# Attention rounds: VectorE's gate and weight work moved into the wait for the exponential, second head's query tiles in another order

### What is the reference?

```python
def _forgetting_attention(q, k, v, fg_logit, q_g, k_g):
    ...
    for blk in range(S // Q_BLOCK):      # 8 tiles of 128 queries
        q0 = blk * Q_BLOCK
        L = q0 + Q_BLOCK                 # tile j looks at 128*(j+1) keys
        s = jnp.einsum('bhqd,bhkd->bhqk', q[:, :, q0:L], k[:, :, :L],
                       preferred_element_type=jnp.float32) * scale
        s = s + F[:, :, q0:L, None] - F[:, :, None, :L]
        ...
        p = jax.nn.softmax(s, axis=-1)
        outs.append(jnp.einsum('bhqk,bhkd->bhqd', p.astype(v.dtype), v[:, :, :L]))

def _hgrn2(q, f_logit, i, lb):
    ...
    logf = jnp.logaddexp(jnp.log(lbf), jnp.log1p(-lbf) + jax.nn.log_sigmoid(z))
    kk = (1 - lbf) * jax.nn.sigmoid(-z)
    ...
        b = jnp.cumsum(gb, axis=2)
        ...
        new_state = (jnp.exp(b_last[:, :, 0, :])[..., None] * state
                     + jnp.einsum('bhsk,bhsv->bhkv', kb * jnp.exp(b_last - b), vb))
```

### What was edited?

Four things. (1) VectorE's extra work of the attention steps, which stood after the tile's own operations and so ahead of the next row maximum, is issued between a tile's row maximum and its reciprocal: the normalising of the previous HGRN head's output, the three weight splits (steps 2, 7, 12 in place of 0, 6, 11), and the gates. (2) The two gate multiplications are spread over steps 9 and 10, and the eight scans, all in step 12 before, come in three pieces in steps 11, 13 and 14. (3) The subtraction and the multiplication for kd_cols move from steps 13 and 15 to 15 and 16, and ScalarE's exponential between them from 14 to 15. (4) The second head's tiles are taken in the order 6, 7, 4, 5, 2, 3, 0, 1 in place of 0 to 7.

```diff
--- before.py
+++ after.py
@@ -484,6 +484,8 @@
         ATTN_TURN = 4
         T_ALL = 4 * KH + 1
 
+        Q_TILE = [*range(TT), 6, 7, 4, 5, 2, 3, 0, 1]
+
         def qk_tiles(a, n):
             return (stage, qk_f) if n == 0 else (k_stage, k_f)
 
@@ -907,7 +909,7 @@
 
             def scores(i, n):
 
-                e, j = n // TT, n % TT
+                e, j = n // TT, Q_TILE[n]
                 qt = slice(j * P, (j + 1) * P)
                 L = (j + 1) * P
                 if n == 0:
@@ -926,7 +928,7 @@
                 last.then_inc(t_S, 1)
 
             def turn_probs(i, n):
-                j = n % TT
+                j = Q_TILE[n]
                 pe.wait_ge(t_P, 2 * TT * i + n + 1)
                 if n == 0:
                     pe.wait_ge(a_vlo, i + 1)
@@ -938,7 +940,7 @@
                 last.then_inc(t_T, 1)
 
             def pv(i, g):
-                jg = 2 * (g % (TT // 2))
+                jg = Q_TILE[2 * g]
                 if g == 0:
                     pe.wait_ge(a_vlo, i + 1)
                     pe.wait_ge(g_mixed, i)
@@ -1446,7 +1448,7 @@
                     if n == 10:
                         act.wait_ge(g_gates, 4 * i + 1)
                         act.activation(f_cols[:, :], f_cols[:, :], ACT.Ln, bias=ln_floor[:, 0:1]).then_inc(g_ln, 1)
-                    if n == 14:
+                    if n == 15:
                         act.wait_ge(g_kd0, i + 1)
                         act.activation(kd_cols[:, :], kd_cols[:, :], ACT.Exp).then_inc(g_e, 1)
                 act.wait_ge(m_copied, 2 + 10 * i + 6)
@@ -1972,13 +1974,13 @@
                 mix_lo(4 + PER_I * i + pos, 0, pos % 2)
 
             def row_max(i, n):
-                L = (n % TT + 1) * P
+                L = (Q_TILE[n] + 1) * P
                 dve.wait_ge(t_S, 2 * TT * i + n + 1)
                 dve.tensor_reduce(neg_max[:, n % 2:n % 2 + 1], pair(2)[:, 0:L], AX_X, ALU.max, negate=True
                                   ).then_inc(t_max, 1)
 
             def scale_probs(i, n):
-                L = (n % TT + 1) * P
+                L = (Q_TILE[n] + 1) * P
                 dve.wait_ge(t_exp, 2 * TT * i + n + 1)
                 dve.reciprocal(row_inv[:, n % 2:n % 2 + 1], row_sum[:, n % 2:n % 2 + 1]).then_inc(t_inv, 1)
                 dve.wait_ge(t_inv, 2 * TT * i + n + 1)
@@ -1986,60 +1988,59 @@
                                   ALU.mult).then_inc(t_P, 1)
 
             def pT_lo_tile(i, n):
-                j = n % TT
+                j = Q_TILE[n]
                 half = lambda t: t[:, 0:j + 1, (n % 2) * P:(n % 2 + 1) * P]
                 dve.wait_ge(t_hi, 2 * TT * i + n + 1)
                 dve.tensor_tensor(half(pT_lo), pair(1)[:, 0:(j + 1) * P].rearrange("p (t k) -> p t k", k=P),
                                   half(pT_hi).bitcast(F32), ALU.subtract).then_inc(t_lo, 1)
 
             def out_group(i, g):
-                e, jg = g // (TT // 2), 2 * (g % (TT // 2))
+                e, jg = g // (TT // 2), Q_TILE[2 * g]
                 r = slice(HD * e, HD * e + HD)
                 dve.wait_ge(t_PV, TT * i + g + 1)
                 dve.tensor_copy(mixed[r, i, jg * P:(jg + 2) * P], ps[r, 3, g % 2, 0:2 * P]).then_inc(t_O, 1)
+
+            def gate_step(i, n):
+
+
+                if n == 9:
+                    dve.wait_ge(g_sig, 4 * i + 1)
+                    dve.tensor_scalar(f_cols[:, :], f_cols[:, :], one_less_lb[:, bass.ds(i, 1)],
+                                      lb[:, bass.ds(i, 1)], ALU.mult, ALU.add).then_inc(g_gates, 1)
+                if n == 10:
+                    dve.wait_ge(g_sig, 4 * i + 2)
+                    dve.tensor_scalar(kk[:, :], kk[:, :], one_less_lb[:, bass.ds(i, 1)], None, ALU.mult
+                                      ).then_inc(g_gates, 1)
+                if n in (11, 13, 14):
+                    dve.wait_ge(g_ln, i + 1)
+                    for t in {11: (0, 1, 2), 13: (3, 4, 5), 14: (6, 7)}[n]:
+                        ts = slice(t * P, (t + 1) * P)
+                        last = dve.tensor_tensor_scan(z_b[:, ts], ones[:, :], f_cols[:, ts], 0.0, ALU.mult, ALU.add)
+                    if n == 14:
+                        last.then_inc(g_b, 1)
+                if n == 15:
+                    dve.wait_ge(g_b, i + 1)
+                    bv = z_b[:, :].rearrange("p (t r) -> p t r", r=P)
+                    dve.tensor_tensor(kd_cols[:, :].rearrange("p (t r) -> p t r", r=P),
+                                      bv[:, :, P - 1:P].broadcast_to([P, TT, P]), bv, ALU.subtract).then_inc(g_kd0, 1)
 
             def attention(i, pending):
                 for n in range(2 * TT + 2):
                     if n < 2 * TT:
                         row_max(i, n)
-                    if n < 2 * TT:
+                        if n == 1 and pending:
+                            mix_hgrn_out(i)
+                        if n in (2, 7, 12):
+                            round_lo(i, {2: 1, 7: 2, 12: 3}[n])
+                        gate_step(i, n)
                         scale_probs(i, n)
                     if 1 <= n <= 2 * TT:
                         pT_lo_tile(i, n - 1)
                     if n == 0 and pending:
                         rms_inverse(hgrn_rms, i)
-                    if n == 1 and pending:
-                        mix_hgrn_out(i)
                     if n >= 3 and n % 2 == 1:
                         out_group(i, (n - 3) // 2)
-                    if n == 0:
-                        round_lo(i, 1)
-                    if n == 6:
-                        round_lo(i, 2)
-                    if n == 11:
-                        round_lo(i, 3)
-
-
-                    if n == 9:
-                        dve.wait_ge(g_sig, 4 * i + 1)
-                        dve.tensor_scalar(f_cols[:, :], f_cols[:, :], one_less_lb[:, bass.ds(i, 1)],
-                                          lb[:, bass.ds(i, 1)], ALU.mult, ALU.add).then_inc(g_gates, 1)
-                        dve.wait_ge(g_sig, 4 * i + 2)
-                        dve.tensor_scalar(kk[:, :], kk[:, :], one_less_lb[:, bass.ds(i, 1)], None, ALU.mult
-                                          ).then_inc(g_gates, 1)
-                    if n == 12:
-
-                        dve.wait_ge(g_ln, i + 1)
-                        for t in range(TT):
-                            ts = slice(t * P, (t + 1) * P)
-                            last = dve.tensor_tensor_scan(z_b[:, ts], ones[:, :], f_cols[:, ts], 0.0, ALU.mult, ALU.add)
-                        last.then_inc(g_b, 1)
-                    if n == 13:
-                        dve.wait_ge(g_b, i + 1)
-                        bv = z_b[:, :].rearrange("p (t r) -> p t r", r=P)
-                        dve.tensor_tensor(kd_cols[:, :].rearrange("p (t r) -> p t r", r=P),
-                                          bv[:, :, P - 1:P].broadcast_to([P, TT, P]), bv, ALU.subtract).then_inc(g_kd0, 1)
-                    if n == 15:
+                    if n == 16:
                         dve.wait_ge(g_e, 3 * i + 1)
                         dve.tensor_tensor(kd_cols[:, :], kd_cols[:, :], kk[:, :], ALU.mult).then_inc(g_kdT, 1)
```

### What did one profiled run look like?

One profiled execution on the slowest core, in us unless ns is written; L12 is line 12 of the kernel. 1 busy time (PEld: TensorE's weight loads), 2 busy tenths in 40 slices (PEclk: granted clock), 3 DMA queues, 4 the chain that ended last, 5 costly groups with the idle time before them and its releaser, 6 DMA issues.

```text
span 2167.6 us, 27991 instructions
## 1 busy us (share of the span) xinstructions
PE 2073.1 (96%) x10081; PEld 1731.2 (80%) x10081; DVE 1361.2 (63%) x1903; ACT 848.4 (39%) x1219; POOL 123.6 (6%) x211
## 2 busy tenths in 40 slices
PE   4999999999999998998998998899999999999998
PEld 4888888887888877877886877787888888888787
DVE  6987777755563666566566566737866666633434
ACT  5433333322243465455456455424433333322322
POOL 6000000002200000000000000000000000000000
PEclk7999999999999999999999999899999999999999
DMA  9344454338744410100110110232223232254443
GB/s 366 91 136 130 123 145 138 104 107 310 247 155 145 131 36 20 31 20 21 31 30 12 30 30 20 97 118 78 69 87 87 87 87 75 74 216 144 148 161 121
DMA packets 181918, 230.88 MB, mean 107 GB/s; under 512 B 7508, under 2 KB 137676, under 8 KB 180812
## 3 DMA queue, kind: packets, MB, share of 16 engines
q1 hardware_dynamic: 155300, 132.72, 20.4%
q0 software_dynamic: 23424, 84.16, 11.7%
q10 hardware_dynamic: 3112, 12.86, 1.6%
HBM read 189.59 MB, written 40.11 MB: 106 GB/s over the span
## 4 chain that ended last, share of the span: by engine, by line
PE 80%; DVE 8%; ACT 5%; issue 3%; DMA 3%; SPq 0%; POOL 0%; ACTq 0%; DVEq 0%
PE ps L725 25%; PE ps L727 24%; PE ps L726 24%; PE ps L988 1%; DMA ada_late<-in_w_ada_dram 1%; PE ps L936 1%; DVE neg_max L1977 1%; DMA ada_second<-in_w_ada_dram 1%; ACT probs L1403 1%; PE ps L740 1%; PE ps L922 1%; PE ps L733 1%; DMA x_rows<-in_x_dram 1%; PE ps L925 0%; ACT pT_hi L1411 0%
## 5 line engine op out<-in xcount | busy, mean ns | idle before, releaser
L725 PE MATMUL ps<-h_hi,w_hi 128*128 128x512 f32 x720 | 291.7, 405 | 11.3 <-DVE h_lo L1735 4.8
L727 PE MATMUL ps<-h_hi,w_lo 128*128 128x512 f32 x720 | 285.3, 396 | 0.0
L726 PE MATMUL ps<-h_lo,w_hi 128*128 128x512 f32 x720 | 284.6, 395 | 0.0
L725 PE MATMUL ps<-da_hi,dw_hi 128*128 128x512 f32 x704 | 277.1, 394 | 4.2 <-DVE dw_lo L1839 4.2
L726 PE MATMUL ps<-da_lo,dw_hi 128*128 128x512 f32 x704 | 275.5, 391 | 0.0
L727 PE MATMUL ps<-da_hi,dw_lo 128*128 128x512 f32 x704 | 275.3, 391 | 0.0
L725 PE MATMUL ps<-T_hi,op_hi 128*128 128x512 f32 x640 | 249.4, 390 | 0.0
L727 PE MATMUL ps<-T_hi,op_lo 128*128 128x512 f32 x640 | 249.0, 389 | 0.0
L726 PE MATMUL ps<-T_lo,op_hi 128*128 128x512 f32 x640 | 249.0, 389 | 0.0
L1210 ACT ACTIVATE op_hi<-S_f 128x512 fp32r<-128x512 f32 x160 | 100.9, 633 | 309.5 <-PE ps L727 299.4
L1836 DVE TENSOR_TENSOR da_lo<-act_raw,da_hi 128x512 fp32r<-128x512 f32 x88 | 60.9, 692 | 212.7 <-ACT da_hi L1259 212.6
(11 more groups left out here) (287 smaller groups left out, 3597.0 us busy)
## 6 DMA issues: line engine op xcount, KB each, us to landing
w_raw<-in_ffn_w_out_dram POOLq DMA_DIRECT2D x84, 512.0 KB, 3.8
raw<-in_ffn_w_in_dram SPq DMA_DIRECT2D x44, 512.0 KB, 5.4
raw_odd<-in_ffn_w_in_dram SPq DMA_DIRECT2D x44, 512.0 KB, 5.8
act_rows<-act_out SPq DMA_DIRECT2D x44, 512.0 KB, 3.4
act_raw<-act_rows SPq DMA_DIRECT2D x88, 256.0 KB, 2.6
ada_ring<-in_w_ada_dram POOLq DMA_DIRECT2D x32, 512.0 KB, 3.8
raw<-in_w_in_mix_dram SPq DMA_DIRECT2D x29, 512.0 KB, 3.9
ada_late<-in_w_ada_dram POOLq DMA_DIRECT2D x24, 512.0 KB, 4.6
```

What stands on the lines that cost most here:

```text
L725: pe.matmul(dst, whi, mhi, start=start, stop=False)
L726: pe.matmul(dst, whi, mlo, start=False, stop=False)
L727: return pe.matmul(dst, wlo, mhi, start=False, stop=stop)
```

### What were the times without the change?

| | before |
|---|---|
| time, median of 3 (us) | 2172.6 (2169.93 to 2174.67) |
| profiled execution: its time / its span (us) | 2169.41 / 2167.6 |
| mean granted TensorE clock | 0.983 |
| TensorE matmul busy | 2073.1 us, 96% |
| VectorE busy | 1361.2 us, 63% |
| ScalarE busy | 848.4 us, 39% |

### Did it help?

Faster: a run takes 1.2% less time than it did.

The kernel after takes 2145.06 us (median of 4 runs, 2144.16 to 2151.68) against 2173.64 us before in the same comparison: ratio 0.9878, 95% interval 0.986 to 0.9897, so 22 to 30 us faster. The profiled execution has a span of 2142.6 us against 2167.6 us, at a mean granted clock of 0.982 against 0.983.

What follows compares the result with a forecast made beforehand. TensorE was taken to set the time, its idle stretches lost; waits for exponentials would fall from 6.5 to about 1.2 us a round, gaining 5.2 us a round, 21 us in four: 2152 us, range 2146 to 2161.

Steps and rivals of the forecast that it cites:

- Side work ahead of a row maximum is what makes TensorE wait: Second head of attention: scans (2.63 us) and kd_cols subtraction (1.23 us) ahead of a row maximum feed TensorE's waits.
- A piece of 1.23 us overruns the hole by little, and only the scaling is late: VectorE's 1.17 us idle for the exponential: a 1.23 us piece slightly overruns, delaying probability scaling, needed only a step later.
- Long tiles where ScalarE swaps tables give TensorE work while it waits: Second head: long tiles, with more matmuls per step, stand at sigmoid and logarithm table swaps; no separate size given.
- The way to the other side: Long tiles' chains behind table swaps outgrow TensorE's longer steps: waits grow about 1.3 us a round, 2178 us; slower 0.02.
- 1.2 us of waits left in a round: Attention: of 6.5 us TensorE waits for exponentials in each round, about 1.2 us was expected to remain.
- some tenths more: Small waits expected elsewhere in a round, beside 0.5 us staying and about 0.4 us at the second head's start.
- A wait taken away gives its own length: Attention: waits falling from 6.5 to about 1.2 us were counted as 5.2 us gained a round, 21 us in four.
- The gain is kept behind the attention: The recurrence behind attention begins with TensorE's own work, so the gain, 21 us in four rounds, should be kept.

### Why was the prediction right, and where its sizes were off?

The forecast was 2152 us, 21 us gained, with a range of 2146 to 2161 us. The measured median is 2145.06 us, 28.6 us gained (22 to 30 us by the interval). That median lies 0.9 us below the range; the ratio 0.9878 applied to the 2172.6 us from which the forecast counted gives 2146.1 us, just inside. The direction and the mechanism were right, the gain was put too small.

**Main cause.** TensorE waited less for exponentials: 7.7 us in place of 26.1 us over the four attention stretches, and these stretches shrank from 355.9 to 331.0 us, 24.9 of the 25.0 us between the two traces. The larger part comes from VectorE's side work (gates, scans, weight splits), which no longer stands ahead of the next row maximum. With that alone, and the old order of tiles, the waits fell to 13.2 us, the stretches by 17.0 us, and the time to a ratio of 0.9946 (8 to 16 us). The new order adds the rest: with it the waits fell from 13.2 to 7.7 us, the stretches by another 7.9 us, and the ratio from 0.9946 to 0.9878.

**How far the two parts need each other.** The new order alone gave a ratio of 0.9991, nothing measurable, where on top of the new places it gave some 15 us. Most of that difference is not waits: alone, the order took 3.2 us of waits away (26.1 to 22.9 us), on top of the new places 5.5 us. Much of the rest goes with the clock. In the trace with the order alone TensorE's granted clock stood at half for 30.7 us of the four attention stretches, against 13.7 us before, and over all runs its mean clock was the lowest (0.9771). With all 47 runs set to one clock by a common slope, the change gives 26.4 us, the new places alone 16.7 us and the new order alone 6.1 us, so that 3.6 us (give or take 2.6) are left that need both. This is a fit and not an experiment, and what lowered the clock was not isolated.

**"Side work ahead of a row maximum is what makes TensorE wait": right, and shown.** A reduction of 1.2 us that nobody needs, put into six steps of each round, cost 3.6 us in all between row maximum and reciprocal (the hole in which VectorE waits for the exponential; this cost is not clear of noise), and 14.0 us behind the step's last work. VectorE did the same 29 us more in both. What counted was the place in the chain, not the load.

**"A piece of 1.23 us overruns the hole by little, and only the scaling is late": right for the piece looked at.** A weight split of 1.22 us fills its hole with no idle time left, and no wait came of it. With the filler on top, one wait of about 0.3 us a round did come, through the delayed split of the transposed tile. Whether the scans had to be cut into three pieces for this, no run shows: cutting, moving and delaying the side work were changed together.

**"Long tiles where ScalarE swaps tables give TensorE work while it waits": right, with the side work moved or not.** The waits behind the sigmoids (0.66 us) and the logarithm (0.91 us) are gone in the kernel after, and with the new order alone as well. The order alone lost most of this again behind the gates and the weight split, which stood ahead of the row maxima of long tiles: waits of 1.81 and 1.66 us where the kernel before had 0.63 and 1.31 us. The rows of ScalarE at the logarithm in the kernel after:

```profile
991.47 1.02 ACT L1413 ACTIVATE pT_hi<-ps 128x1024 fp32r<-128x1024 f32 x1
992.50 1.28 ACT L1450 ACT_TABLE_LOAD   x1
993.79 1.15 ACT L1450 ACTIVATE f_cols<-f_cols,ln_floor 128x1024 f32<-128x1024 f32 x1
994.96 1.28 ACT L1405 ACT_TABLE_LOAD   x1
996.26 0.90 ACT L1405 ACTIVATE probs<-ps,neg_max 128x768 f32<-128x768 f32 x1
```

It is the same 3.7 us block as with short tiles, but TensorE's step beside it holds the product of tiles 6 and 7 with v and takes 6.3 us, where the step of the old order took 4.8 us, a wait included. In the old order, with the side work already moved, the wait behind this block grew from 0.91 to 1.35 us. The Trainium skill ("ScalarE: Activation LUTs", section "What ACT_TABLE_LOAD costs") gives about 1283 ns for the load, as here, and a drain of about 1380 ns more for every switch. In these rows the load starts 0.01 us after the activation before it has ended (991.47 + 1.02) and the logarithm 0.01 us after the load: there is no room for such a drain, and the measurement decides.

**The way to the other side, longer chains of long tiles behind the table swaps,** did not come: where it was feared the waits vanished, and the order alone, though it made two other waits longer, still took 3.2 us of waits away.

**"1.2 us of waits left in a round": too low.** Measured were 1.9 us (7.7 / 4). In the second round the wait of 0.5 us in the first head stayed (0.50), the one at the start of the second head was put at 0.4 us and is 0.76 us, and "some tenths more" are 0.43 and 0.29 us. This mistake alone would have made the gain smaller.

**"A wait taken away gives its own length": the term that was mis-sized.** The sum counted 5.2 us a round from the rows of waits alone (6.5 less 1.2 is 5.3, which changes little). A removed wait gives more. With the tiles in the old order and the side work moved, three of the old waits vanish between identical work, and the steps they stood in can be compared:

| wait removed (us) | step before | step with it gone | shorter by |
|---|---|---|---|
| 0.63 | 3.67 | 2.80 | 0.87 |
| 1.31 | 4.85 | 3.42 | 1.43 |
| 0.70 | 5.80 | 4.87 | 0.93 |

Each is worth 0.12 to 0.24 us more than its row. The rows count idle time from the drawn end of the last matmul, here a transpose of the tile before. In the kernel before, ahead of two of these waits:

```profile
990.72 0.38 PE L936 MATMUL ps<-ident,probs 128*128 128x128 f32 x2
...
999.83 0.27 PE L936 MATMUL ps<-ident,probs 128*128 128x128 f32 x1
```

One transpose is drawn 0.27 us long, two 0.38 us, so the second starts 0.11 us after the first: some 0.16 us of a wait can hide under the last bar. That this is the whole reason is not shown. The Trainium skill ("Perfetto Trace Analysis", section "Tensor Engine Instruction (MATMUL, LD_WEIGHTS)") says that this end is computed and not observed; what the rows show agrees. The 15 waits that are gone, at 0.12 to 0.24 us each, make an estimated 1.8 to 3.6 us more.

**Other small waits, which the sum left out,** went too: the transposes' waits for the low part (0.7 us) and the wait for the normaliser of the last HGRN output in the first steps (1.5 us; this one varies, 0 to 2.6 us in the traces of the kernels with the new places). Waits saved by row 26.1 - 7.7 = 18.4, plus 2.2, plus the estimated 1.8 to 3.6 us make 22.4 to 24.2 us of the 24.9; the part of the second term that varies keeps this an account of the one pair of traces. What lies between that and the 28.6 us of the medians is within the interval of the ratio.

**"The gain is kept behind the attention": right.** The recurrence between two attention stretches takes 65.5 us in every round of both kernels but one, where the clock fell for part of it.

### What carries over to other kernels?

On an engine that serves a tight loop between two others, put side work directly behind the instruction that hands over (here the row maximum), while the partner works, and not ahead of it: the same 1.2 us cost 3.6 us or 14.0 us over 24 places. When steps differ in length, let the longest ones meet the other engines' unavoidable blocks (table loads), and take side work out of the chain as well, as long tiles make the waits behind it longer (1.31 to 1.66 us, 0.63 to 1.81 us). And price a removed wait of TensorE a little above its row, here by 0.12 to 0.24 us.

### What did the runs show of the hardware?

TensorE's clock moved some of these times. Its level falls to 1.2 GHz for 3 to 7 us at a time, and a stretch that is otherwise equal pays for it: one recurrence round of the kernel after took 67.86 us in place of 65.5 us. In two stretches of it (913.8 to 917.2 us and 924.0 to 927.4 us) the granted clock was 0.50 and 0.51, and 128x512 matmuls are drawn 0.63 us in place of 0.39 us. In the kernel with the new order alone such a fall came 1.6 us after the end of the wait of 1.81 us, behind a tile's scores and three ordinary matmuls (timeline, then the granted clock of the stretch, the last number but two):

```profile
999.63 0.39 PE L729 MATMUL ps<-h_hi,w_lo 128*128 128x512 f32 x1
999.85 0.58 PE L727 MATMUL ps<-h_hi,w_hi 128*128 128x512 f32 x1
1000.24 0.63 PE L728 MATMUL ps<-h_lo,w_hi 128*128 128x512 f32 x1
```

```profile
999.85:1002.57 2.72, 2.72 (x8) 2.13 (x7) 1.35 (x2) 2.69 (x3) 0.00 (x0) 0.51 0.00 0
```

Between 780 and 1440 us the granted clock was at its lower level for 27 us before, 34 us after, 31 us with the new places alone and 44 us with the new order alone. The mean clocks over all runs: 0.9798 before (17 runs), 0.9808 after (4), 0.9780 with the new places alone (6) and 0.9771 with the new order alone (12). Fitting one common slope to the 47 runs (1.35 us per 0.001 of clock) puts all at clock 0.980: 26.4 us gained by the change, 16.7 by the new places, 6.1 by the new order, and the filler at +3.1 and +13.5 us. By this fit the new order alone does shorten the work a little, and the lower clock that came with it hid that. Which waits bring the clock down was not isolated: waits of 1.6 to 1.9 us in that kernel were followed by such a fall in some rounds and not in others, and in the recurrence it fell without any wait ahead (at 913.8 us of the kernel after). This stays open.
